# Expert biases loaded once, one gate tile kept from the start, and the token gathers moved to the head of a pass

**Profiler page.** How to read it: one execution, slowest core, us unless ns; L and a number is a source line. 1 busy time by engine, 2 the same in 40 slices (tenths; PEclk the granted TensorE clock), 3 DMA queues, 4 the chain that set the end, 5 groups by cost and what they waited for, 6 DMA issues and landing times.

```text
span 1485.2 us, 22950 instructions
## 1 busy us (share of the span) xinstructions
PE 1413.5 (95%) x9884; PEld 818.1 (55%) x9884; DVE 505.6 (34%) x954; ACT 301.9 (20%) x483; POOL 181.4 (12%) x60
## 2 busy tenths in 40 slices
PE   9999999999999999999999999898898998998987
PEld 8999889998987973333333333333333333333332
DVE  3783227483805642222222222211222222112223
ACT  5676455341304111001001001000010010000101
POOL 5676531001005500000000000000000000000000
PEclk9999999999999999999999999999999999999999
DMA  7645430211028389999999999999999999999994
GB/s 242 185 157 156 129 114 3 86 31 53 8 83 286 112 364 402 427 427 428 427 427 427 428 428 427 427 428 427 428 427 428 427 428 427 428 428 427 427 427 198
DMA packets 78384, 461.86 MB, mean 311 GB/s; under 512 B 5489, under 2 KB 47985, under 8 KB 53618
## 3 DMA queue, kind: packets, MB, share of 16 engines
q1 hardware_dynamic: 78322, 460.95, 76.2%
HBM read 459.88 MB, written 1.05 MB: 310 GB/s over the span
## 4 chain that ended last, share of the span: by engine, by line
PE 66%; DMA 26%; DVE 5%; issue 1%; ACT 1%; SPq 0%; DVEq 0%
PE ps L994 22%; DMA ring<-in_w_gate_up 14%; DMA arena<-in_w_gate_up 12%; PE ps L673 5%; PE ps L1025 5%; PE ps L485 4%; PE ps L486 4%; PE ps L487 4%; PE ps L1005 2%; PE ps L612 2%; PE ps L620 2%; PE ps L968 2%; DVE arena L1822 1%; PE ps L1012 1%; PE ps L976 1%
## 5 line engine op out<-in xcount | busy, mean ns | idle before, releaser
L1379 ACT ACTIVATE arena<-arena 128x512 f32<-128x512 f32 x32 | 20.2, 630 | 849.3 <-DVE arena L1816 849.3
L994 PE MATMUL ps<-ring,arena 128*64 128x512 f32 x768 | 174.8, 601 | 16.2 <-DMA ring<-in_w_gate_up 16.2
L994 PE MATMUL ps<-scr,arena 128*64 128x512 f32 x768 | 171.1, 595 | 15.2 <-DMA scr<-in_w_gate_up 15.2
L1816 DVE TENSOR_SCALAR arena<-ps 128x512 f32<-128x512 f32 x32 | 22.1, 692 | 443.5 <-PE ps L1005 443.5
L485 PE MATMUL ps<-scr_r 128*128 128x256 f32 x448 | 129.8, 290 | 2.0 <-DVE scr_r L1419 2.0
L1892 POOL TENSOR_TENSOR ring_r<-ring,scr_r 128x2048 fp32r<-128x2048 f32 x26 | 120.1, 4623 | 66.2 <-ACT scr_r L1101 66.1
L486 PE MATMUL ps<-scr_r 128*128 128x256 f32 x448 | 126.7, 283 | 0.0
L487 PE MATMUL ps<-scr_r,ring_r 128*128 128x256 f32 x448 | 126.6, 283 | 0.0
L994 PE MATMUL ps<-arena 128*64 128x512 f32 x512 | 113.9, 594 | 12.5 <-DMA arena<-in_w_gate_up 12.5
L994 PEld LDWEIGHTS ps<-ring,arena 128*64 128x64 f32 x768 | 53.5, 138 | 128.9 <-issue 100.4
L994 PEld LDWEIGHTS ps<-scr,arena 128*64 128x64 f32 x768 | 54.6, 137 | 124.8 <-issue 108.7
(11 more groups left out here) (395 smaller groups left out, 1905.6 us busy)
## 6 DMA issues: line engine op xcount, KB each, us to landing
ring<-in_w_gate_up SPq DMA_DIRECT2D x48, 2048.0 KB, 32.0
scr<-in_w_gate_up SPq DMA_DIRECT2D x48, 2048.0 KB, 32.0
arena<-in_w_gate_up SPq DMA_DIRECT2D x32, 2048.0 KB, 33.5
ring<-in_w_down SPq DMA_DIRECT2D x24, 2048.0 KB, 35.9
scr<-in_w_down SPq DMA_DIRECT2D x24, 2048.0 KB, 35.8
ring<-in_w_in SPq DMA_DIRECT2D x37, 1024.0 KB, 5.2
arena<-in_w_down SPq DMA_DIRECT2D x16, 2048.0 KB, 35.9
ring<-in_proj_a SPq DMA_DIRECT2D x4, 1024.0 KB, 6.2
```

The costliest lines, as they stand in the source:

```text
L994: ins = mm(ps[s, 4 + n % 2, :], xgT[:, pp, k, 64 * q:64 * q + 64], slot[:, 2048 * (k % 2) + 512 * n:2048 * (k % 2) + 512 * (n + 1)], start ...
```

**Old kernel.**

- median of 3 runs: 1485.68 us
- profiled execution, its span: 1486.95 us, 1485.2 us
- PE, DVE, ACT busy, share of span: 95%, 34%, 20%
- DMA share, GB/s in most slices of the expert stage: 0.9 or more, 427
- weight tiles issued: 128 gate (w_gate_up), 64 down (w_down), 2048 KB each
- first gate matmul, last down matmul ends: 551.03 us, about 1473.6 us
- bias matmuls (L1005) of the first, second expert of a pair: 1.93 us, 1.09 us

**Reference program.**

```python
def _moe(h, router_w, router_b, w_gu, b_gu, w_down, b_down):
    ...
    logits = (xt @ router_w + router_b).astype(f32)
    top_val, top_idx = lax.top_k(logits, TOP_K)
    gate = jax.nn.softmax(top_val, axis=-1)
    ...
    def expert_block(args):
        xblk, e = args
        gu = xblk @ w_gu[e] + b_gu[e]                       # 1024 -> 2048
        return _clamped_swiglu(gu) @ w_down[e] + b_down[e]  # 1024 -> 1024
    ...
    y = jax.ops.segment_sum(yb.astype(f32) * slot_gate[:, None], slot_tok, num_segments=T)

def _clamped_swiglu(gu):
    glu, lin = gu[..., ::2], gu[..., 1::2]
    glu = jnp.minimum(glu, SWIGLU_LIMIT)
    lin = jnp.clip(lin, -SWIGLU_LIMIT, SWIGLU_LIMIT)
    return glu * jax.nn.sigmoid(SWIGLU_ALPHA * glu) * (lin + 1.0)
```

**Modification.** The two loads that bring the biases of all 32 experts stand ahead of the first weight tile; a pair's bias is added by a matmul over 32 rows, with a selector (`chosen_row`) that VectorE writes in each pair. Tile 0 of the last pair is loaded behind the eighth tile into `kept`, two arena regions that nothing uses then, and its place in the ring is passed over. Each pass gathers its first pair's tokens itself, behind the wait on the number of passes; the last pair gathers none. The last two pairs stand behind the loop. `act_h` lies where `glu` was, and one `actT` is moved.

```diff
+        gate_rows = [cst[a:a + 32, K_M4 + P:K_M4 + P + 1024] for a in (32, 64)]
+        one_of = R[3][:, 928:960]
+        chosen_row = R[3][:, 0:P].rearrange("p (q s) -> p q s", q=2)
...
+        lin, act_h = R[3][:, 1536:2048], glu
+        actT = [a.rearrange("p (c s) -> p c s", c=4) for a in (lora.rearrange("p c s -> p (c s)"), R[3][:, 1024:1536])]
+        kept = arena[:, 16384:20480]
+        FINAL = NE // 2 - 1
...
-            def biases(pair, e, q):
-
-                sp.wait_ge(S("brow_used"), 2 * pair + q + 1)
-                if q:
-                    load(brow1, b_gu[bass.ds(e + 1, 1), :].rearrange("e (n f) -> (e n) f", n=4), "brow_in1")
-                else:
-                    for n in range(2):
-                        load(brow0[n], b_gu[bass.ds(e, 1), 1024 * n:1024 * (n + 1)], "brow_in0")
+            def kept_instead(pair, pp):
+
+                sp.wait_ge(S("tiles_used"), 12 * pair + 1)
+                sp.sem_inc(tile(pp, 0)[0], 16)
...
             load(bdn, A["b_down"].rearrange("l e c -> (l e) c"), "moe_rows_in")
+            for n in range(2):
+                load(gate_rows[n], b_gu[:, 1024 * n:1024 * (n + 1)], "moe_rows_in")
...
-                    if n in (3, 7):
-                        biases(pair, e, n // 4)
...
+            for n in range(4, 8):
+                weights(0, 0, 0, n)
+            load(kept, w_gu[:, 2 * FINAL, 0:4096], "kept_in")
+            rest(0, 0, 0, 8)
             rest(1, 2, 1)
...
+            def quads(b, first):
+
+                with sp.Fori(first, NE // 4 - 1) as i:
+                    for pp in range(2):
+                        rest(NE // 2 * b + 2 * i + pp, 4 * i + 2 * pp, pp)
+                rest(NE // 2 * b + FINAL - 1, 2 * FINAL - 2, 0)
+                kept_instead(NE // 2 * b + FINAL, 1)
+                rest(NE // 2 * b + FINAL, 2 * FINAL, 1, 1)
...
-                if q:
-                    pe.wait_ge(S("brow_in1"), 16 * pair + 16)
-                else:
-                    pe.wait_ge(S("brow_in0"), 32 * pair + 32)
+                if q == 0:
+                    pe.wait_ge(S("row_chosen"), pair + 1)
                 for n in (0, 2, 1, 3):
                     s = slice(64 * (n // 2), 64 * (n // 2) + 64)
-                    one, row = bias_row(q, n)
-                    ins = mm(ps[s, 4 + n % 2, :], one, row, start=False, stop=True, skip_group_check=True)
-                ins.then_inc(S("brow_used"), 1)
+                    at = 32 * (1 + n // 2)
+                    ins = mm(ps[s, 4 + n % 2, :], chosen_row[at:at + 32, q, :], gate_rows[n // 2][:, 512 * (n % 2):512 * (n % 2 + 1)], start=False, stop=True, skip_group_check=True)
+                ins.then_inc(S("gates_ready"), 1)
...
+            def pair_of_experts(pair, quad, pp, last=False):
+
+                gates_of(0, pair, quad, pp, last)
+                if not last:
+                    pe.wait_ge(S("sel_made"), pair + 2)
+                    pe.wait_ge(S("pt_copied"), pair + 1)
+                    gather(0)
...
             stay_awake(12)
             pe.wait_ge(S("act_step"), 4)
-            pe.wait_ge(S("sel_made"), 1)
-            gather(0)
             pe.wait_ge(S("pos_read"), 1)
-            pe.wait_ge(S("moe_rows_in"), 32)
-            gated_bias(0)
-            pe.wait_ge(S("xg_copied"), 1)
-            gather(1)
-            for bank in range(1, 4):
+            pe.wait_ge(S("moe_rows_in"), 64)
+            for bank in range(4):
                 gated_bias(bank)
             pe.wait_ge(S("passes_known"), 1)
             n = pe.value_load(passes[0:1, 0:1], min_val=1, max_val=T // slots)
             with pe.Fori(0, n) as b:
-                with pe.Fori(0, NE // 4) as i:
+                pe.wait_ge(S("sel_made"), NE // 2 * b + 1)
+                pe.wait_ge(S("y_copied"), NE * b + 1)
+                gather(0)
+                pe.wait_ge(S("xg_copied"), NE * b + 1)
+                gather(1)
+                with pe.Fori(0, NE // 4 - 1) as i:
                     for pp in range(2):
                         pair_of_experts(NE // 2 * b + 2 * i + pp, NE // 4 * b + i, pp)
+                pair_of_experts(NE // 2 * b + FINAL - 1, NE // 4 * b + NE // 4 - 1, 0)
+                pair_of_experts(NE // 2 * b + FINAL, NE // 4 * b + NE // 4 - 1, 1, last=True)
...
+            then(V.tensor_tensor(one_of, cst[:, K_ID + 32:K_ID + 64], cst[:, K_ID + 64:K_ID + 96], ALU.add))
...
+                V.tensor_copy(chosen_row, one_of[:, bass.ds(e, 2)].unsqueeze(2).broadcast_to([P, 2, 64])).then_inc(S("row_chosen"), 1)
```

More of the change, by code:

```diff
@@ L277, in hybrid_block @@
         glu, sgm = R[6][:, 1024:1536], R[6][:, 1536:2048]
-        act_h, lin = R[3][:, 1024:1536], R[3][:, 1536:2048]
-        actT = [a.rearrange("p (c s) -> p c s", c=4) for a in (lora.rearrange("p c s -> p (c s)"), R[8][:, 0:512])]
+        lin, act_h = R[3][:, 1536:2048], glu
+        actT = [a.rearrange("p (c s) -> p c s", c=4) for a in (lora.rearrange("p c s -> p (c s)"), R[3][:, 1024:1536])]
+        kept = arena[:, 16384:20480]
+        FINAL = NE // 2 - 1
         slot_at = ((ring, 4096), (ring, 8192), (arena, 8192), (arena, 2048), (scr, 0), (scr, 4096), (scr, 8192), (ring, 0))
@@ L409, in _ @@
                 weights(0, 0, 0, n)
-            biases(0, 0, 0)
             sp.wait_ge(S("pj_ready"), 12)
@@ L416, in rest @@
                     weights(pair, e, pp, n)
-                    if n in (3, 7):
-                        biases(pair, e, n // 4)
-            rest(0, 0, 0, 4)
+            for n in range(4, 8):
+                weights(0, 0, 0, n)
+            load(kept, w_gu[:, 2 * FINAL, 0:4096], "kept_in")
+            rest(0, 0, 0, 8)
             rest(1, 2, 1)
-            with sp.Fori(1, NE // 4) as i:
-                for pp in range(2):
-                    rest(2 * i + pp, 4 * i + 2 * pp, pp)
+            def quads(b, first):
[5 more added lines that the diff above has]
+                rest(NE // 2 * b + FINAL, 2 * FINAL, 1, 1)
+            quads(0, 1)
             sp.wait_ge(S("passes_known"), 1)
@@ L428, in _ @@
                 with sp.Fori(1, n) as b:
-                    with sp.Fori(0, NE // 4) as i:
-                        for pp in range(2):
-                            rest(NE // 2 * b + 2 * i + pp, 4 * i + 2 * pp, pp)
+                    quads(b, 0)
             for q in range(2 * NT):
@@ L441, in _ @@
             mm, tr = nc.tensor.matmul, nc.tensor.transpose
-            for name, v in (("tiles_used", 8), ("brow_used", 2)):
+            for name, v in (("tiles_used", 8),):
                 pe.sem_inc(S(name), v)
@@ L977, in gather, with gates_of @@
                 ins.then_inc(S("xg_ready"), 1)
-            def gates_of(q, pair, quad, pp):
+            def gates_of(q, pair, quad, pp, last=False):
                 pe.wait_ge(S("xg_copied"), 2 * pair + 2)
@@ L989, in gates_of @@
                     if k % 2 == 0:
-                        arrived, slot, count = tile(pp, 4 * q + k // 2)
-                        pe.wait_ge(arrived, 48 * quad + count)
+                        if last and q == 0 and k == 0:
+                            slot = kept
+                            pe.wait_ge(S("kept_in"), 16)
+                        else:
+                            arrived, slot, count = tile(pp, 4 * q + k // 2)
+                            pe.wait_ge(arrived, 48 * quad + count)
                     for n in (0, 2, 1, 3):
@@ L1013, in transposed_act, with down_of @@
                 ins.then_inc(S("at_ready"), 1)
-            def down_of(q, pair, quad, pp):
+            def down_of(q, pair, quad, pp, last=False):
                 pe.wait_ge(S("at_copied"), 2 * pair + q + 1)
-                if q:
+                if q and last:
+                    pe.wait_ge(S("pt_copied"), pair + 1)
+                elif q:
                     pe.wait_ge(S("xg_copied"), 2 * pair + 4)
@@ L1039, in pair_of_experts @@
                 gates_of(1, pair, quad, pp)
-                pe.wait_ge(S("xg_copied"), 2 * pair + 3)
-                gather(1)
+                if not last:
+                    pe.wait_ge(S("xg_copied"), 2 * pair + 3)
+                    gather(1)
                 scatter(1 - pp, (2,))
@@ L1045, in pair_of_experts @@
                 scatter(1 - pp, (3,))
-                down_of(1, pair, quad, pp)
+                down_of(1, pair, quad, pp, last)
             stay_awake(12)
             pe.wait_ge(S("act_step"), 4)
-            pe.wait_ge(S("sel_made"), 1)
-            gather(0)
             pe.wait_ge(S("pos_read"), 1)
-            pe.wait_ge(S("moe_rows_in"), 32)
-            gated_bias(0)
-            pe.wait_ge(S("xg_copied"), 1)
-            gather(1)
-            for bank in range(1, 4):
+            pe.wait_ge(S("moe_rows_in"), 64)
+            for bank in range(4):
                 gated_bias(bank)
@@ L1813, in activation @@
             def activation(q, pair):
-                dve.wait_ge(S("brow_used"), 2 * pair + q + 3)
+                dve.wait_ge(S("gates_ready"), 2 * pair + q + 1)
```

(19 more changed lines are left out.)

**Outcome.** New time over old: 0.9959, so close to no change.

The changed kernel takes 1480.46 us (median of 12 runs, 1476.35 to 1484.49), the kernel before 1486.1 us beside it (12 runs): a ratio of 0.9959, 95% interval 0.995 to 0.9968. It is faster by 0.4%, 5.6 us. The prediction was 1475.0 us, a gain of 10.6.

A forecast was written before the change was run, and what follows sets the result against it. The prediction took the weight stream to bound the expert stage: biases -8.5, kept tile -4.9 and later start +2.8 sum to -10.6 us, giving 1475.0 us, 8 in 10 between 1472.0 and 1479.0.

The forecast's parts named there:

- What bounds the stage: Expert stage: the weight stream sets the time, DMA engines full at 427 GB/s, a pair taking 59.37 us with TensorE busy 54.50.
- The bias term: Weight stream: each pair loses 0.57 us to its two one-row bias loads; gone in 15 pairs, -8.5 us.
- The kept tile: Stream's pause from about 551.5 us: the kept tile fits in, leaving the stream behind it one tile shorter, -4.9 us.
- The start of the pass: Four bias products, then gathers with waits, end at about 553.8 us instead of 551.03; tile 8 starts later, +2.8 us.
- a fall of the clock: Rival at the pass's start: TensorE's clock falls in its waits, costing 5 us instead of 2.8; no separate chance given.
- The last pair: Kernel's end: one exposed gather goes (2.05 us), second bias group grows from 1.09 to about 1.9; end follows stream within 0.3.

**Why the gain was half of the forecast: the biases, and the clock at the start.**

The main cause of the measured gain of 5.6 us: the weight stream is carried out faster, by the early bias loads and by one tile that goes into its pause, and the new order at the start of the pass takes 3.2 us of that back. With the first gathers alone put back in their old place the kernel took 1479.2 and 1477.6 us in two series, where the changed kernel beside them took 1481.8 and 1481.6; with the new order alone put into the kernel before, that went from 1486.3 to 1489.5 us. The forecast gain was 10.6 us. Two of its steps failed: the biases, forecast at 8.5 us, gave 3.6 when moved alone, and a lower mean clock of TensorE, left out of the sum, cost 2.2.

Below, a tile is one weight transfer of 2 MB, counted from 0, twelve for a pair of experts. The mean clock is the granted clock of TensorE averaged over an execution. "At equal clock" means by one straight-line fit of time against mean clock over 151 executions of eight kernels, 1.2 us for 0.001; its differences between kernels have a standard error of 0.3 to 0.5 us.

- **What bounds the stage** was named rightly: the stream. Behind tile 51 all tiles of the kernel without bias loads landed 4.90 us apart (686.32 us for 140), and a pair went from 59.37 to 58.84 us.
- **The bias term failed.** The forecast took the 0.57 us that a pair lost to its small loads, in the last pairs of the trace, and multiplied it by all 15 pairs: 8.5 us. With the biases alone moved ahead the kernel gained 3.6 us (ratio 0.9974, 0.9965 to 0.9983), 4.0 at equal clock. The records of landings show why the product was wrong. A tile has landed when the last of 16 DMA engines has brought its part, and the engines don't wait for each other. The two one-row loads of a pair are one packet of 4096 bytes each and run one behind the other (0.17 and 0.16 us), so one engine falls behind a little in every pair. In the kernel before, the first engine to finish a tile was 2.25 us ahead of the landing at tile 50, 2.92 at tile 64, 3.44 at 76, 3.95 at 88, 4.47 at 100; in the changed kernel it stayed at 3.6 from tile 19 on. Until about tile 51 the landings were hardly held up, and the biases cost 0.5 us over 39 tiles (191.68 against 191.19; without bias loads other traces had 191.2 to 192.8, so that is within the spread); behind it they cost 6.0 us (692.28 against 686.32 us for 140 tiles). The same split came out in all eleven traces: 692.3 and 692.6 us with bias loads, 686.3 and 686.4 without, 681.4 to 683.0 for one tile less. It fits an engine with the small loads that falls behind from the start and becomes the last of the sixteen only about there; this is inferred from the distances, as the trace doesn't name the engines. Of the 0.52 us by which the distance grew in a pair the two packets account for 0.33.
- Not all of the 6.5 us that the stream gained behind tile 12 reached the end. Between the last landing and the end 1.3 us more passed; 0.8 of these are the second bias group of the last pair, now 1.86 us instead of 1.02. And tile 12 landed 9.70 us after its issue instead of 8.09. That was a draw: in other runs without bias loads it was 8.2 to 10.0, and with the bias loads and the new start 9.68. So 5.2 us of the 6.5 should have reached the end, and 4.0 did at equal clock; the difference stays open. What makes tile 12 late was not shown either; packets of 16 KB with instructions ran on a queue of their own at 568 and 593 us in the traces of both the kernel before and the changed one.
- The Trainium skill, DMA: Bandwidth & Descriptors, section "Why a DMA increments its semaphore by 16 and not by 1", says that a DMA runs on up to 16 engines which finish independently, and that only the full count means that all data has landed. The trace agrees: of the sixteen 4-byte packets that end tile 100 in the kernel before, the first came 4.47 us ahead of the landing.
- **The kept tile** went about as forecast, at 4.9 us. Loaded in its turn instead, with nothing kept, the kernel took 1487.65 us; at equal clock that is 4.1 us more than the changed kernel, as measured 6.
- **The start of the pass** was forecast at 2.8 us, all of it from a later first gate product, and failed in what it left out. In the traces that product came 1.9 to 2.1 us later at the full clock; the new order cost 2.6 us at equal clock in the kernel before and 1.3 in the changed one. The forecast named a fall of the clock as an unlikely extra and left it out of the sum. In fact the mean clock was 0.9956 in 63 executions of the kernel before and 0.9938 in 27 of the changed one, which by the fit costs 2.2 us. It was 0.9955 with the biases alone moved and 0.9953 with the old start in the changed kernel; it was 0.9946 with the new start alone, 0.9943 in the changed kernel with the last gathers back, and 0.9923 without the kept tile. So the new start is the one part whose removal alone was seen to bring the clock back, but alone it gave 0.0010 of the 0.0018, and why the clock was lowest without the kept tile is open.
- In the traces with the new start TensorE dropped from 2.4 to 1.2 GHz at 546 to 549 us in four of seven, for 3.4, 3.4, 10.2 and 13.7 us, during or just behind the bias products over 32 rows, which a wait of 0.69 us precedes. In the four with the old start it dropped once, at 551.5 us, and there too just behind such products (three banks from 548.27 us, 2.84 us), with no wait shown ahead of them. What lets it fall stays open: 13 unneeded matmuls in the later waits came too late and changed nothing (1481.45 us).
- Nor does busy time tell these traces apart. In the three stretches of 5 us from 540 us on TensorE was busy 4.32, 4.39 and 3.90 us in the first trace of the changed kernel, whose clock stayed full, and 4.97, 4.89 and 5.00 in the kernel before, whose clock fell. The Trainium skill, TensorE: Matmul & The Clock Gate, "What's actually happening", says that the clock is set by how busy TensorE has been recently. These two traces don't bear that out by themselves, as the busier one lost its clock.
- **The last pair** was put at nothing, with the end following the stream within 0.3 us. In the first trace of the changed kernel the last tile landed 9.2 us earlier and the end came 8.8 earlier, 16.1 us behind the last landing instead of 15.6. In its two other traces it came 17.5 and 17.7 us behind. There TensorE's clock fell at 1432 to 1433 us, for 3.4 us, within or just after a wait of 2.1 us for VectorE behind its bias products, where a gather had stood before. That happened in four of the seven traces without the last pair's gathers and in none of the four with them, so this part has a share in the lower clock too. Without these gathers the kernel is 1.6 us shorter at equal clock; the means as measured differ by 1.05 us, within the noise.

Put together at equal clock: biases 4.0, kept tile 4.1, last gathers 1.6 less, new start 1.3 to 2.6 more: 7.1 to 8.4 us, where the fit gives 7.4 for the whole change. The lower clock takes 2.2 of them; the means as measured differ by 5.2 us.

**What to carry to other kernels.**

Small loads in the queue of a large stream can cost little at first and more later: here 0.5 us over 39 tiles and 6.0 over the next 140. Measure the distance of landings early and late in the stream before multiplying. When work is moved out of a tuned start, look at what it was hiding: here two gathers and three bias products covered each other's waits. When the order of work on TensorE changes, compare the granted clock of many executions, as one trace shows one draw.

**What the runs showed of the hardware that was not expected.**

- One execution of a kernel can show the clock at half for 13.7 us on end (546.4 to 560.1 us) while TensorE is busy 11.9 of them, with waits of 0.78 and 0.93 us between its groups.
- Executions of the same kernel differed by 10 us (1476.35 to 1486.31), and their mean clock (0.997 to 0.991) accounts for about 7 of them by the fit.
- The 16 DMA engines kept their distances over a whole stage: in the changed kernel the first was 3.6 us ahead of the landing at every tile from 19 to 191.
